# A hybrid encoder step on eight cores: the sample's attention moved to the start, the per-pair work split into three streams, and each FFN tile beside one pair

## What was changed

The order becomes: front ends of the sample, of PRE and of pair 0 together with the sample's attention and the recurrences of the sample and PRE; then the pairs. In pair p three streams run beside the attention: `mix` of the block done before, `lru` (the recurrence of pair p, not of p+1), and `front` of pair p+1. The streams share two PSUM banks, and `HOLDS` keeps one stream from taking a bank that another still holds. Whole FFN tiles (up and down) run beside odd pairs, and none beside even ones; tile 0 is the sample's one block, tile 8 (two blocks) runs alone at the end. The cached latents come in quarters of 8 blocks through three places, and one cast of FFN weights is issued after each quarter. Below, the old `bg` step lists, the other engines' step lists and changed semaphore counts are left out.

```diff
-PRE = -1
-SAMPLE = NOWN
-SBLK = NX
-NBG = 35
+
+SAMPLE, PRE = -2, -1
+NA = 19
+NLRU = 14
+NMIX = 12
 NUP = 16
 NDN = 35

-UBASE = [0]
+SBASE = [(NB + 1) * _s for _s in range(5)]
+UBASE = [SBASE[4]]
 for _p in range(NOWN):
     UBASE.append(UBASE[-1] + 4 * _p + 4)
-for _s in range(4):
-    UBASE.append(UBASE[-1] + NB + 1)
+
+def blocks_of(q):
+
+    return [0] if q == SAMPLE else [1] if q == PRE else [2 * q + 2, 2 * q + 3]
+
+def key_block(b):
+
+    return b - 1 if b else NB
+
+def quarter_place(n):
+
+    return 8 + 8 * (n % 3)

 def sample_steps():

-    out = [("k", 0, 0), ("k", 0, 1)]
+    out = [("k", 0, 0)]
     for st in range(4):
         for i in range(NB + 1):
             out.append(("u", st, i))
-            if i == 7 or i == 15:
-                out.append(("k", st, 2 + i // 8))
-            if i == 23 and st < 3:
-                out.append(("k", st + 1, 0))
-        if st < 3:
-            out.append(("k", st + 1, 1))
+            n = 4 * st + i // 8 + 1
+            if i % 8 == 3 and n < 16:
+                out.append(("k", n // 4, n % 4))
         out += [("d", st, NB + 1), ("d", st, NB + 2), ("n", st, 0), ("t", st, 0)]
     return out

@@ -57,66 +69,105 @@
 SAMPLE_STEPS = sample_steps()
...
+HOLDS = {
+    "a": {1: (0, 2), 3: (1, 4), 5: (1, 7, 0, 8), 8: (1, 10), 9: (0, 10), 11: (0, 12, 1, 12), 13: (0, 14, 1, 14), 15: (0, 16, 1, 16), 17: (0, 18, 1, 18)},
+    "b": {3: (0, 4, 1, 5), 6: (0, 7, 1, 8)},
+    "m": {1: (0, 2), 3: (0, 7, 1, 7), 10: (0, 11)},
+}
 def order(*streams):

-    toks = []
-    for n, (name, first, count, lo, hi) in enumerate(streams):
-        for i in range(count):
-            toks.append((lo + (hi - lo) * (i + 0.5) / count, n, name, first + i))
-    return [(name, i) for _, _, name, i in sorted(toks)]
-
+    left = [list(range(first, first + count)) for _, first, count, _, _ in streams]
+    held = {0: None, 1: None}
+    out = []
+    while any(left):
+        best = None
+        for n, (name, first, count, lo, hi) in enumerate(streams):
+            if not left[n]:
+                continue
+            step = left[n][0]
+            take = HOLDS.get(name[0], {}).get(step, ())
+            if any(held[b] and held[b][0] != n for b in take[0::2]):
+                continue
+            at = lo + (hi - lo) * (step - first + 0.5) / count
+            if best is None or at < best[0]:
+                best = (at, n, name, step, take)
+        _, n, name, step, take = best
+        left[n].pop(0)
+        out.append((name, step))
+        for b in held:
+            if held[b] == (n, step):
+                held[b] = None
+        for b, release in zip(take[0::2], take[1::2]):
+            held[b] = (n, release)
+    return out
+
+def run_program(start, fg, fg_sample, front, lru, mix, ff):

     start()
-    for tok, i in order(("a", 0, NBG, 0.0, 0.7), ("b", 0, NBG, 0.35, 1.0)):
-        bg(i, PRE if tok == "a" else 0, None)
+    for tok, i in order(("as", 0, NA, 0.0, 0.24), ("ap", 0, NA, 0.215, 0.42), ("f", 0, len(SAMPLE_STEPS), 0.25, 1.0),
+                        ("bs", 0, NLRU, 0.27, 0.5), ("bp", 0, NLRU, 0.5, 0.72), ("a0", 0, NA, 0.44, 0.94)):
+        if tok == "f":
+            fg_sample(*SAMPLE_STEPS[i])
+        elif tok in ("as", "ap", "a0"):
+            front(i, {"as": SAMPLE, "ap": PRE, "a0": 0}[tok])
+        else:
+            lru(i, SAMPLE if tok == "bs" else PRE)
     for p in range(NOWN):
-        streams = [("f", 0, 4 * p + 6, 0.0, 1.0), ("b", 0, NBG, 0.0, 1.0)]
-        if p >= 2:
-            streams.append(("w", 0, NUP, 0.36, 1.0) if p % 2 == 0 else ("w", NUP, NDN, 0.0, 1.0))
+        streams = [("f", 0, 4 * p + 6, 0.0, 1.0), ("m", 0, NMIX, 0.0, 0.33), ("b", 0, NLRU, 0.04, 0.8)]
+        if p + 1 < NOWN:
+            streams.append(("a", 0, NA, 0.08, 1.0))
+        if p % 2:
+            streams.append(("w", 0, NUP + NDN, 0.0, 1.0))
         for tok, i in order(*streams):
             if tok == "f":
                 fg(i, p)
+            elif tok == "m":
+                mix(i, p)
+            elif tok == "a":
+                front(i, p + 1)
             elif tok == "b":
-                bg(i, p + 1, p - 1 if p else None)
+                lru(i, p)
             else:
-                ff(i, p // 2 - 1)
-    for tok, i in order(("f", 0, len(SAMPLE_STEPS), 0.0, 1.0), ("b", 0, 12, 0.0, 0.2), ("w", 0, NUP + NDN, 0.2, 1.0)):
-        if tok == "f":
-            fg_sample(*SAMPLE_STEPS[i])
-        elif tok == "b":
-            bg(i, None, NOWN - 1)
-        else:
-            ff(i, 7)
-    for i in range(12):
-        bg(i, None, SAMPLE)
+                ff(i, p // 2)
+    for i in range(NMIX):
+        mix(i, NOWN)
     for i in range(NUP + NDN):
         ff(i, 8)

 def tile_blocks(k):

-    return 2 if k < 8 else 1
+    return 2 if k else 1
+
+def tile_first(k):
+
+    return 2 * k - 1 if k else 0

...
-    t.krc = nc.alloc_sbuf_tensor_at("krc", [128, NB, 32], BF16, offset=x0_off)
...
+    hid_off = sb_ptr[0]
     t.hid = sb("hid", [128, 32, 256], BF16)
+    t.xl_s = nc.alloc_sbuf_tensor_at("xl_s", [128, 4, 4, 35], F32, offset=hid_off)
+    t.krc = nc.alloc_sbuf_tensor_at("krc", [128, 3, 8, 32], BF16, offset=hid_off + 4096)
...
+    def front(k, q):
+        i = q + 2
+        j = q + 1 if q >= 0 else 0
         bl = blocks_of(q)
         n = 128 * len(bl)
         two, own = len(bl) == 2, q != PRE
-        if k == 8:
+        if k == 1:
             norm_tr(0, bl[0])
-        elif k == 9 and two:
+        elif k == 3 and two:
             norm_tr(1, bl[1])
+        elif k == 5:
+            kv_mm(bl[0], 0)
+            if own:
+                q_mm(j)
+        elif k == 8 and two:
+            kv_mm(bl[1], 128)
+        elif k == 9 and own:
+            q_tr(j)
         elif k == 11:
-            kv_mm(bl[0], 0)
-        elif k == 12 and own:
-            q_mm(q)
-        elif k == 14 and two:
-            kv_mm(bl[1], 128)
-        elif k == 15 and own:
-            q_tr(q)
-        elif k == 17:
+            if own:
+                q_lat(j, 0)
             kv_tr(q, i)
+        elif k == 13:
             if own:
-                q_lat(q, 0)
-        elif k == 19:
+                q_lat(j, 1)
             lin(i, 0, n)
+        elif k == 15:
             if own:
-                q_lat(q, 1)
-        elif k == 21:
-            if own:
-                q_rope(q)
+                q_rope(j)
             lin(i, 1, n)
-        elif k == 23 and own:
-            q_rope_tr(q)
-        elif k == 24 and own:
-            own_gate(q)
-        elif k == 25:
+        elif k == 17 and own:
+            q_rope_tr(j)
+            own_gate(j)
+
+    def lru(k, q):
+        i = q + 2
+        n = 128 * len(blocks_of(q))
+        if k == 3:
             gate(i, 0, n)
-        elif k == 26:
+        elif k == 4:
             gate(i, 1, n)
-        elif k == 28:
+        elif k == 6:
             gate(i, 2, n)
+        elif k == 7:
             gate(i, 3, n)
+
+    def mix(k, j):
+        if k == 1 and j:
+            out_tr(j)
+        elif k == 3:
+            mix_mm(j)
+        elif k == 10:
+            mix_tr(j)

...
-            use = SUSE["k", st, i]
+            use, n = SUSE["k", st, i], 4 * st + i
             _, sk = score_bank(use)
-            pe.wait_ge(s[f"d_V{i}"], 16 * (st + 1))
+            pe.wait_ge(s[f"d_V{n % 3}"], 16 * (n // 3 + 1))
             for j in range(8):
-                ins = pe.transpose(sk[:, j * 128:(j + 1) * 128], t.V[:, i * 8 + j, 0:128], t.ident_bf[:])
+                ins = pe.transpose(sk[:, j * 128:(j + 1) * 128], t.V[:, quarter_place(n) + j, 0:128], t.ident_bf[:])
             ins.then_inc(s["s_ktr"], 1)
             _, sk = score_bank(use + 1)
-            pe.wait_ge(s[f"d_kc{i}"], 16 * (st + 1))
+            pe.wait_ge(s[f"d_kc{n % 3}"], 16 * (n // 3 + 1))
             for j in range(8):
-                ins = pe.transpose(sk[0:32, j * 128:(j + 1) * 128], t.krc[:, i * 8 + j, :], t.ident_bf[:])
+                ins = pe.transpose(sk[0:32, j * 128:(j + 1) * 128], t.krc[:, n % 3, j, :], t.ident_bf[:])
...
+        setup_over(pool, s)
+        for n in range(3):
+            cache_load(n)
+
+    def cache_load(n):
+
+        st, i, pl = n // 4, n % 4, quarter_place(n)
+        bs = slice(i * 8, i * 8 + 8)
+        pool.dma_start(out=t.V[:, pl:pl + 8, 0:128], in_=t.cckv[st].rearrange("(b p) r -> p b r", p=128)[:, bs, :]).then_inc(s[f"d_V{n % 3}"], 16)
+        pool.dma_start(out=t.krc[:, n % 3, :, :], in_=t.ckr[st].rearrange("(b p) r -> p b r", p=128)[:, bs, :]).then_inc(s[f"d_kc{n % 3}"], 16)
+
...
-    def cache_load(st, i):
-
-        bs = slice(i * 8, i * 8 + 8)
-        pool.wait_ge(s["s_xs"], NX)
-        pool.wait_ge(s["s_PV"], UBASE[15] + 16 * i + 16 if st == 0 else UBASE[15 + st] + 8 * i + 8)
-        pool.dma_start(out=t.V[:, bs, 0:128], in_=t.cckv[st].rearrange("(b p) r -> p b r", p=128)[:, bs, :]).then_inc(s[f"d_V{i}"], 16)
```

(225 more changed lines are left out.)

249 lines of the change are left out of this document (75 added, 174 removed).

## The program it belongs to

```python
xn = rms_norm(x, g_pre_mix)
x_lru, gate, c_q, c_kv, k_r = split(xn @ w_in)         # 512 | 512 | 256 | 128 | 32 columns
xc, conv_new = causal_conv(x_lru, conv0, conv_w, conv_b)
h, h_last = rglru(xc, h0, w_a, b_a, w_i, b_i, lam)      # a scan along the frames
y_lru = h * gelu(gate)
q = rms_norm(c_q, g_q) @ w_uq                           # 8 heads: 64 latent-side + 32 rotary columns
ckv_new = rms_norm(c_kv, g_kv); krope_new = apply_rope(k_r, cos, sin)
q_lat = einsum('bthn,rhn->bthr', q_nope, w_uk)
o_lat = softmax((q_lat @ ckv + q_rope @ krope) * ATTN_SCALE, masked by chunk) @ ckv
o_mla = einsum('bthr,rhv->bthv', o_lat, w_uv)
x = x + rms_norm(concat([y_lru, o_mla]) @ w_out, g_post_mix)
hid = relu(rms_norm(x, g_pre_mlp) @ w_up)               # 1024 -> 4096
x = x + rms_norm(hid**2 @ w_down, g_post_mlp)
```

## Where the time went without the edit

| what | before |
|---|---|
| median of 3 runs | 1952.74 us (1949.43 to 2040.96) |
| profiled execution | 1952.57 us; span 1950.7 us on the slowest core (7); the cores 1890.5 to 1950.7 us |
| busy, core 7 | PE 1364.9 us (70%), ACT 973.7 (50%), DVE 604.0 (31%), POOL 200.9 (10%) |
| DMA queues, share of 16 engines | hardware queue 32.7% (199.16 MB), software queue 12.2% (24.30 MB: casts and cache loads) |
| granted TensorE clock, mean on core 7 | 0.882 of full speed |
| first front end's normalisation (`xs`) | starts at 90.69 us |
| first two normalisations of the attention output (`oln`) | start at 277.37 and 359.03 us |
| costliest lines | exponentials 346.7 us of ACT; FFN matmuls 281.9 and 289.6 us of PE |

### Its profile

One profiled execution on the slowest core, in us unless ns is written; L12 is line 12 of the kernel. 1 busy time (PEld: TensorE's weight loads), 2 busy tenths in 40 slices (PEclk: granted clock), 3 DMA queues, 4 the chain that ended last, 5 costly groups with the idle time before them and its releaser, 6 DMA issues.

```text
span 1950.7 us, 35539 instructions; the slowest of 8 cores (1890.5 to 1950.7 us)
## 1 busy us (share of the span) xinstructions
PE 1364.9 (70%) x11792; PEld 1005.9 (52%) x11792; DVE 604.0 (31%) x1362; ACT 973.7 (50%) x2126; POOL 200.9 (10%) x235
## 2 busy tenths in 40 slices
PE   0441043478587858786896989698988998688755
PEld 0130023365465737564664667566655766477543
DVE  2341043333533443334335242524233232301200
ACT  0353053554546455564656565667575655544310
POOL 2000000020011002100200120012000210142010
PEclk9975577799899979998998999899998999899957
DMA  8179763144334424432342343233322346468545
GB/s 217 49 101 109 102 76 91 35 143 149 117 111 144 132 76 134 141 113 91 131 145 92 97 131 123 99 94 129 118 82 80 120 106 102 76 153 161 134 127 197
DMA packets 110750, 225.73 MB, mean 116 GB/s; under 512 B 56944, under 2 KB 61680, under 8 KB 110064
## 3 DMA queue, kind: packets, MB, share of 16 engines
q1 hardware_dynamic: 73904, 199.16, 32.7%
q0 software_dynamic: 36672, 24.30, 12.2%
HBM read 235.99 MB, written 28.52 MB: 136 GB/s over the span
## 4 chain that ended last, share of the span: by engine, by line
PE 51%; ACT 16%; DVE 12%; issue 9%; DMA 7%; another core or an unknown queue 3%; DVEq 0%; ACTq 0%; SPq 0%; POOL 0%; POOLq 0%
PE bank L664 11%; PE bank L682 9%; PE bank L586 4%; PE bank L587 4%; PE bank L602 4%; PE bank L511 3%; PE bank L445 3%; DVE t_i L1057 2%; DMA wr<-wff_bf 2%; ACT PT L892 2%; DMA wff_bf<-w_ffn 2%; DMA stg_in<-w_in 2%; PE bank L509 2%; ACT t_i L782 1%
## 5 line engine op out<-in xcount | busy, mean ns | idle before, releaser
L892 ACT ACTIVATE PT<-bank 128x512 bf16<-128x512 f32 (+1 forms) x640 | 346.7, 554 | 395.4 <-PE bank L587 275.3
L664 PE MATMUL bank<-xn2T,wr 128*128 128x256 bf16 (+1 forms) x2304 | 281.9, 281 | 50.0 <-ACT rl L921 47.0
L682 PE MATMUL bank<-wr,hid 128*128 128x256 bf16 x2176 | 289.6, 279 | 33.5 <-DMA wr<-wff_bf 17.7
L664 PEld LDWEIGHTS bank<-xn2T,wr 128*128 128x128 bf16 x2304 | 223.3, 104 | 86.3 <-issue 61.4
L602 PEld LDWEIGHTS bank<-V,PT 128*128 128x128 bf16 x2176 | 175.1, 102 | 163.1 <-issue 50.9
L602 PE MATMUL bank<-V,PT 128*128 128x129 bf16 x2176 | 221.4, 227 | 33.4 <-ACT PT L892 24.0
L682 PEld LDWEIGHTS bank<-wr,hid 128*128 128x128 bf16 x2176 | 206.4, 100 | 70.4 <-issue 42.8
L1324 POOL TENSOR_TENSOR hid<-rl 128x512 bf16<-128x512 f32 (+1 forms) x144 | 149.3, 1037 | 838.0 <-ACT rl L921 838.0
L586 PE MATMUL bank<-qlatT,KT 128*128 128x512 bf16 x544 | 217.6, 400 | 22.8 <-ACT PT L892 22.0
L587 PE MATMUL bank<-qrT,krT 128*128 128x512 bf16 x544 | 217.9, 401 | 0.0
L921 ACT ACTIVATE rl<-bank 128x512 f32<-128x512 f32 (+1 forms) x144 | 82.4, 572 | 206.4 <-PE bank L664 206.3
(11 more groups left out here) (181 smaller groups left out, 1929.2 us busy)
## 6 DMA issues: line engine op xcount, KB each, us to landing
wr<-wff_bf SPq DMA_DIRECT2D x288, 512.0 KB, 3.8
x_in<-xp_all SPq DMA_DIRECT2D x33, 512.0 KB, 4.5
wff_bf<-w_ffn POOLq DMA_DIRECT2D x16, 1024.0 KB, 33.6
x<-xp_all SPq DMA_DIRECT2D x16, 512.0 KB, 5.4
y_own<-ff_sb SPq DMA_DIRECT2D x16, 512.0 KB, 3.1
stg_in<-w_in SPq DMA_DIRECT2D x8, 720.0 KB, 10.1
V<-cckv POOLq DMA_DIRECT2D x16, 256.0 KB, 5.6
ckv_p<-kv_f SPq DMA_DIRECT2D x33, 64.0 KB, 3.2
```

The costliest lines, as they stand in the source:

```text
L664: ins = pe.matmul(bank[F][:, f2 * n:(f2 + 1) * n], t.wr[c % 3][:, ch, f2 * 128:(f2 + 1) * 128], t.xn2T[:, ch, 0:n], start=ch == 0, stop=ch ...
L682: ins = pe.matmul(bank[F][:, tt * 256:(tt + 1) * 256], t.hid[:, fc, tt * 128:(tt + 1) * 128], t.wr[c % 3][:, fc % 8, :], start=fc == 0 and ...
L892: act.activation(t.PT[u % 3][:, 0:n], src, AF.Exp, scale=ATTN_SCALE).then_inc(s["s_P"], 1)
```

## Expected

Bounds taken: transfers in the opening, fifteen pairs of 93.5 us each, a lone tile's last 106 us. Sum: 330 + 55 + 1,290 + 116 = 1,791 us, plus a little for uneven packing: 1,800 us, range 1,735 to 1,895.

## On the chip

The edit cost 3.0% of the run time.

The kernel became slower: 1.0298 times the time before (95% interval 1.0255 to 1.034). The two undisturbed runs took 2,007.91 and 2,012.61 us, against 1,949.43 to 1,954.31 us before; runs in which the cores of one die ran at a lower clock (up to 2,152.8 us) are left out of the ratio. The profiled core's span is 2006.4 us, 55.7 us above the 1950.7 us of before.

A forecast was written before the change was run, and what follows sets the result against it.

The forecast's parts named there:

- The opening: Start through the sample's attention: about 150 us of casts plus 85 us of cache loads make 235 us, ending near 330 us.
- the tail: Last stretch, a lone two-block FFN tile with the same weights to load: 10 us more, 116 us.
- Pair 0: First pair after the sample's attention: adds 55 us.
- pairs without FFN: Recurrence no longer follows the front end, so these pairs fall to about 50 us early, 70 us late, by PE and ACT work.
- pairs with a whole tile: Pairs with a whole FFN tile beside them: 512 matmuls, about 51 us per tile, so about 95 to 128 us per pair.
- Pair 1 with the sample's one-block tile: Second pair, with the sample's FFN tile beside it: 75 us.
- The forecast's way to slower: Pairs without FFN stay at 82 us, clock near 0.76; whole-tile pairs take 130 us; 2,075 us total; chance of slower 0.07.

## Looking back

### Why the prediction was wrong

The main cause of the slowdown is that a whole FFN tile stands beside one pair and none beside the next. With the changed kernel otherwise kept and the tile spread over two pairs again, the ratio fell from 1.0298 to 1.0077; in the old kernel, gathering the tile alone gave 1.0473. It is not the whole loss. Pairs 2 to 15 took 108.5 us more than before; spreading the tile gave back 42.6 us of that, and the other 65.9 us came with the rest of the change, the second cause: three streams on two shared banks, in a new order. Gathering alone, in the old kernel, cost 99.4 us in these pairs. So the two causes overlap: 99.4 and 65.9 us apart, 108.5 us together. What follows takes the forecast step by step.

**The opening and the tail came out close.** The forecast put the end of the sample's attention near 330 us, from 150 us of casts and 85 us of cache loads; it came at 312.8 us. That transfers bound this stretch fits the trace: the DMA engines were busy for 0.84 of the time from 90 to 313 us, and loads of the cache make up 40% of the stretch in the chain of work that ended last. But the queue of the casts and cache loads was busy for 77.4% of it, about 173 us and not 235, so a part of the close number is luck. Pair 0 was put at 55 us and took 51.9. The tail was put at 116 us and took 118.1. The opening with the sample's attention gained 77.3 us against the kernel before.

**The step that failed: pairs without FFN were to fall to about 50 us early and 70 us late, since the recurrence no longer follows the front end.** They took 68.4 us (pair 2) to 93.4 us (pair 14), 553.4 us for the seven, where the forecast, at 60 us on average, means 420. The old single chain, with the tile gathered beside the next pair, took the same: 68.2 us in pair 2, 528.2 us for the seven. So splitting the chain shortened nothing: a pair was priced by its work on TensorE and ScalarE, and the waits between engines, put at next to nothing, are a large part of it (TensorE was idle for 166 of the 553 us). Each engine still takes the work of all streams in one fixed order, and TensorE, ScalarE and VectorE hand over to each other in turn. Rows of the timeline after, in pair 2 (start, duration, instruction, idle time before it), show such waits:

```profile
472.15 0.38 PE L640 MATMUL bank<-qlatT,KT 128*128 128x512 bf16 x1
...
478.62 1.23 DVE L1214 TENSOR_TENSOR x<-x,mix_sb 128x1024 f32<-128x1024 f32 x1
478.77 1.01 PE L470 MATMUL bank<-ident_bf,xs 128*128 128x128 bf16 x8 [5.37 <-DVE mix_sb L1209]
...
481.34 0.63 PE L640 MATMUL bank<-qlatT,KT 128*128 128x512 bf16 x1
...
482.56 0.60 ACT L955 ACTIVATE PT<-bank 128x512 bf16<-128x512 f32 x1 [0.51 <-PE bank L641]
...
483.17 1.28 ACT L830 ACT_TABLE_LOAD   x1
484.47 0.47 ACT L830 ACTIVATE t_r<-bank,bhalf 128x256 f32<-128x256 f32 x1
...
494.07 0.63 PE L640 MATMUL bank<-qlatT,KT 128*128 128x512 bf16 x1
494.50 0.63 PE L641 MATMUL bank<-qrT,krT 128*128 128x512 bf16 x1
...
495.28 0.60 ACT L955 ACTIVATE PT<-bank 128x512 bf16<-128x512 f32 x1 [5.88 <-PE bank L641]
```

The front end's transposes (L470) wait 5.37 us until the mixing has freed its bank, and the exponential (L955) comes when ScalarE has idled 5.88 us for a score that stood behind other work in TensorE's order. A sum of busy times does not contain such hand-overs.

**The same step, on its other side: pairs with a whole tile were to take 95 to 128 us.** They took 113.4 to 134.6 us, 874 us for the seven, where the middle of the forecast means some 780. A tile was priced at its 51 us of TensorE, and a pair without FFN as if nothing could be hidden in it. In the changed kernel a pair without FFN leaves TensorE idle for 20 to 27 us, and what is put there is cheap: 256 added matmuls in such pairs, 25 us by rate, cost 10.0 us each time. Of the rest 9.4 us went into idle time, and 5.4 us came back as the pair's other matmuls took less time at a granted clock of 0.93 instead of 0.79. Pair 1 with the sample's one-block tile was put at 75 us and took 95.8; no run tried why. The table gives the price of a tile as a seventh of what pairs 2 to 15 take above the same pairs without FFN. For those the even pairs are measured in the kernel with whole tiles (528.2 us in the old structure, 553.4 us in the new one, 527.9 us in the new one with its gates together: there no step of the front end or the mixing comes between the gates of a recurrence), and the odd ones are estimated as the mean of their neighbours, pair 15 by continuing the row:

| kernel | pairs 2 to 15, us | the same without FFN (estimate) | one tile |
|---|---|---|---|
| before, tile over two pairs | 1,319.3 | 1,067 | 36 |
| before, whole tile beside one pair | 1,418.7 | 1,067 | 50 |
| changed, tile over two pairs | 1,385.2 | 1,121 | 38 |
| changed, whole tile | 1,427.8 | 1,121 | 44 |
| changed, gates together, tile over two pairs | 1,353.8 | 1,072 | 40 |
| changed, gates together, whole tile | 1,420.3 | 1,072 | 50 |

By this estimate the tile beside one pair pays 44 to 50 us, most or all of its 51 us, and spread over two 36 to 40 us. A reason that fits is that the first part of the tile uses up one pair's idle time, and the other pair's goes to waste. It is not shown apart from others: in a pair without a tile the granted clock is lower too, and a tile also brings waits for its relu and its weights.

**Not foreseen: table loads.** The three streams put logarithms between the gates' tanh: 69 table loads instead of 39, of 1.283 us each. Keeping the gates together cut them to 37. Beside whole tiles the total stayed the same (ratio 1.0297): pairs 2 to 15 took 7 us less, and in them TensorE's waits for the gates fell from 41.0 to 15.0 us while those for the mixing's result rose from 21.4 to 82.2 us. On the slowest core the opening with pair 0 took 16 us more. With the tile spread, and its first step held back until the mixing is through, it gave about 22 us (1,967.57 to 1,945.13 us). What the loads alone cost is not shown, as both runs also changed the order and the use of the shared banks. The Trainium skill, "ScalarE: Activation LUTs", section "What ACT_TABLE_LOAD costs", states about 1283 ns for a load and 2.66 us for a switch with its drain. The trace agrees on the first with 1,283 ns. It does not on the second: in 61 of 68 switches the activation behind the load started 1.31 to 1.37 us after the end of the one before it, as from 483.16 to 484.47 us in the rows above.

**The forecast's way to slower** was near, with a price somewhat too high: pairs without FFN at 82 us, those with a tile at 130 us, 2,075 us in all. Measured were averages of 79 and 125 us. It was given a chance of 0.07, although the kernel before had nothing in its trace that showed a pair at 50 us: its pair 1, without a tile, took 81.7 us on the slowest core and 61.9 to 63.8 us on cores 1, 2 and 4.

**On the clock.** The granted clock in pairs without FFN was 0.64 to 0.88 of 2.4 GHz, so a part of each ran at the lower level, 1.2 GHz: in pair 2 the same matmul (L640) took 0.38 us at 472 us and 0.63 us at 481 us, with 5.37 us of idle TensorE between. The Trainium skill, "TensorE: Matmul & The Clock Gate", section "Part 1: The HAM clock gate (the "warmup" mystery)", says that an idle array falls to the half rate; the trace agrees, with 0.64 in pair 2, where TensorE was busy for 41.0 of 68.4 us, and 0.96 in pair 3, where it was busy for 90.1 of 113.5. The clock alone does not set the length: raised to 0.89 by the added matmuls, pair 2 took 75.0 us instead of 68.4. It has a part in it: in that run the other matmuls of the seven pairs without a tile kept TensorE busy for 37.6 us less (349.5 instead of 387.1). How much shorter a pair would be at the full clock alone no run shows.

**What stays open.** With the tile spread and the gates together, pairs 2 to 15 still took 34.5 us more than in the kernel before, which ate much of the opening's gain (0.9961 in all). Its trace shows where to look: TensorE waits 59.7 us at the mixing's second transposition, which stands in its order before the mixing's normalised result is there, and 47.6 us at the front end's, whose bank the mixing or a gate still holds; in the kernel before it waited 29 us at these two. Whether the rule on the two shared banks or the order of the streams costs the time was not tried apart.

### What to carry to other kernels

Work that lies mostly on one engine is a filler, and it is worth most where it is spread over all the stretches that wait on hand-overs: here a tile in halves beside two pairs cost 36 to 40 us, a whole one beside one pair 44 to 50 us (estimates). Before a chain is counted as shorter because it is split in two, the price of the stretch without the filler should be measured, as both forms took 68 us here. When streams on ScalarE are interleaved, the functions of both have to be read together, since two streams that each keep their functions together may alternate between tables once merged: here 39 loads became 69.

### What the runs showed of the hardware

256 matmuls were added to a 68 us stretch for 7 us, and the granted clock rose from 0.64 to 0.89 with them. TensorE's busy time in that pair grew by 17.6 us only, from 40.99 to 58.60, where the rate of 838 matmuls in 83.21 us at full clock gives 25 us; the pair's other matmuls took 32.0 us instead of 41.0.

A switch of ScalarE's function table took 1.31 to 1.37 us from the end of one activation to the start of the next in 61 of 68 cases, and the load itself 1.283 us.
